# Router work inside the out-projection, gate calls first, and an output made in rows of tokens

### Which function is being tuned?

```python
xp = xp + yp                       # yp = o @ w_nsa_out: the out-projection
hp = rmsnorm(xp, norm_ffn[i])      # x * rsqrt(mean(x * x) + eps) * g
...
def moe(h, w_router, wg, wu, wd):
    logits = (h @ w_router).astype(jnp.float32)
    top_v, top_i = lax.top_k(logits, TOP_K)          # 2 of 8
    wts = jax.nn.softmax(top_v, axis=-1)
    gate = jnp.sum(jax.nn.one_hot(top_i, N_EXPERTS) * wts[..., None], axis=-2)
    acc = jnp.zeros(h.shape, jnp.float32)
    for e in range(N_EXPERTS):
        acc = acc + gate[..., e, None] * swiglu(h, wg[e], wu[e], wd[e])   # 1024 -> 3584 -> 1024
    return acc.astype(h.dtype)
...
y = rmsnorm(xp + moe(hp, ...), norm_final)
```

### What was edited?

- Router in the out-projection: PE no longer norms x before the router. After each chunk of the out-projection VectorE adds it to xT and multiplies it by the norm's weights (xw); PE makes the logits of that chunk, the sum of squares and the turned rows from xw, while the out-projection goes on. The 1/rms of each token (rs3) is applied later: to the difference of the top logits, to Pm of the first item, and to xn after the first gather. The out-projection rotates over 3 banks in place of 4.
- Gate calls first: in each group all gate calls come ahead of the up calls (with three tiles, the third tile's gate and up calls come between). SP can load a gate slot again after the gate calls (mg_ps), ScalarE starts Silu then, and PE waits for the up tile only where it is used.
- Items in the loop gather their own rows by matmuls at their start; the eighth item's rows are no longer fetched and turned during the seventh, and the loop no longer gathers for an item that may not come.
- Output: during the last group of an item in the loop PE puts x, turned to rows of tokens, into six PSUM banks; after the loop it adds the last item's result to it there, and ScalarE and VectorE norm it in rows. The last scatter, the final norm and the turning after it are gone. The stores are four (88 rows each, the last split).

The diff, cut:

```diff
-                    sp.wait_ge((mgu_ps, mgu_ps, mdn_ps)[kind], i * NG + (g + 1))
+                    sp.wait_ge((mg_ps, mgu_ps, mdn_ps)[kind], i * NG + (g + 1))
...
-            for i in range(LOOP0):
+            for i in range(LOOP0 - 1):
                 fetch_rows(i, ITEM_TILES[i + 1])
+            gp.wait_ge(xe_ps, LOOP0)
+            gp.dma_start(xg[0:TT, :], bc(norm_final, 0, TT)).then_inc(xg_in, 16)
...
+            def after_out(c):
+
+                pe.wait_ge(xw_ready, c + 1)
+                if c == 0:
+                    pe.wait_ge(router_in, 16)
+                for j in range(NTC):
+                    last = mm(banks[0:TT, 7, NE * j:NE * (j + 1)], xw[:, c, j * TT:(j + 1) * TT], router[:, c, :],
+                              start=(c == 0 and j == 0), stop=(c == NC - 1), skip_group_check=True)
+                if c == NC - 1:
+                    last.then_inc(lg_ps, 1)
+                pe.wait_ge(sq_ready, NC * 3 + c + 1)
+                last = mm(banks[:, 0, 0:T], ones, sq[:, c], start=(c == 0), stop=(c == NC - 1))
+                if c == NC - 1:
+                    last.then_inc(ms_ready, 1)
+                if c == 4:
+                    pe.wait_ge(xn_act, 3)
+                for j in range(NTC):
+                    last = tr(banks[0:TT, 1 + j, (c % 4) * P:(c % 4 + 1) * P], xw[:, c, j * TT:(j + 1) * TT], ident)
+                if c % 4 == 3:
+                    last.then_inc(xn_ps, 1)
+
             for c in range(NC):
-                if c >= 4:
-                    pe.wait_ge(wo_added, c - 3)
+                if c >= 3:
+                    pe.wait_ge(wo_added, c - 2)
                 for m in range(8):
                     a, g = divmod(m, GQA)
-                    last = mm(banks[:, 4 + c % 4, 0:T],
+                    last = mm(banks[:, 4 + c % 3, 0:T],
                               slot_view((O_TILE0 + a) % NSLOT, "down")[:, g, c * P:(c + 1) * P], hT[:, m],
                               start=(m == 0), stop=(m == 7))
                 last.then_inc(wo_ps, 1)
-            norm_sums(3)
-            pe.wait_ge(wo_added, 7)
-            keep_clock(5, 6)
-
-
-            for c in range(NC):
-                h_chunk(3, c)
-            pe.wait_ge(router_in, 16)
+                if c:
+                    after_out(c - 1)
+            after_out(NC - 1)
+            pe.wait_ge(rms_ready, 4)
             for j in range(NTC):
-                for c in range(NC):
-                    last = mm(banks[0:TT, 6, NE * j:NE * (j + 1)], hT[:, c, j * TT:(j + 1) * TT], router[:, c, :],
-                              start=(c == 0), stop=(c == NC - 1))
-            last.then_inc(lg_ps, 1)
-            for w in range(6):
-                j, hf = divmod(w, 2)
-                for c in range(4):
-                    last = tr(banks[0:TT, w, c * P:(c + 1) * P], hT[:, 4 * hf + c, j * TT:(j + 1) * TT], ident)
-                last.then_inc(xn_ps, 1)
-
-            keep_clock(2, 7)
+                last = tr(banks[0:TT, 0, j * P:(j + 1) * P], rms[:, j * TT:(j + 1) * TT], ident)
+            last.then_inc(rt_ps, 1)
+
+            keep_clock(2, 4)
...
-            keep_clock(4, 7)
-            pe.wait_ge(xn_act, 3)
-            pe.wait_ge(xn_dve, 3)
+            keep_clock(2, 4)
+            pe.wait_ge(xn_act, 5)
+            pe.wait_ge(xn_dve, 1)
             pe.wait_ge(P_ready, 1)
             gather(ITEM_TILES[0])
-            keep_clock(3, 7)
...
-                for c in range(NC):
-                    for n in range(4 * nt):
-                        kind, k = ((0, n), (1, n - 4), (0, n - 4), (1, n - 6))[0 if n < 4 else 1 if n < 8 else 2 if n < 10 else 3]
-                        if c == 0 and n == 4:
-                            wait_expert_tile(pe, i, MOE_ORDER.index((1, g)))
-                        t, h = divmod(k, 2)
-                        rows, at = (gate_at, up_at)[kind](k)
-                        last = mm(banks[rows, 2 * kind + g % 2, at], xe[:, c, CT * t:CT * (t + 1)],
-                                  (wg, wu)[kind][:, c, 256 * h:256 * (h + 1)],
-                                  start=(c == 0 and k < 4), stop=(c == NC - 1), skip_group_check=True)
-                last.then_inc(mgu_ps, 1)
+
+                def quads(calls, mark=None):
+
+                    for c in range(NC):
+                        for kind, k in calls:
+                            t, h = divmod(k, 2)
+                            rows, at = (gate_at, up_at)[kind](k)
+                            last = mm(banks[rows, 2 * kind + g % 2, at], xe[:, c, CT * t:CT * (t + 1)],
+                                      (wg, wu)[kind][:, c, 256 * h:256 * (h + 1)],
+                                      start=(c == 0 and (kind, k) in BANK_STARTS[nt]), stop=(c == NC - 1),
+                                      skip_group_check=True)
+                            if c == NC - 1 and (kind, k) == mark:
+                                last.then_inc(mg_ps, 1)
+                    return last
+
+                quads([(0, k) for k in range(4)], mark=(0, 3) if nt == 2 else None)
+                wait_expert_tile(pe, i, MOE_ORDER.index((1, g)))
+                if nt == 3:
+                    quads([(0, 4), (0, 5), (1, 4), (1, 5)], mark=(0, 5))
+                quads([(1, k) for k in range(4)]).then_inc(mgu_ps, 1)
...
+            Y_BANKS = (0, 1, 2, 3, 5, 6)
+
+            def rows_of_x(*order):
+
+                for w in order:
+                    j, hf = divmod(w, 2)
+                    for c in range(4):
+                        mm(banks[0:TT, Y_BANKS[w], c * P:(c + 1) * P], xT[:, 4 * hf + c, j * TT:(j + 1) * TT], ident,
+                           start=(c == 0), stop=(c == 3), skip_group_check=True)
+
             def item(i, first, nt, before, after):
+                if not isinstance(i, int):
+                    pe.wait_ge(mhid, i * (2 * NG))
+                    pe.wait_ge(P_ready, i + 1)
+                    gather(nt)
                 for g in range(NG):
                     item_up(i, first, g, nt)
+                    if g == 1:
+                        pe.wait_ge(G_ready, i + 1)
+                    if g == NG - 1 and not isinstance(i, int):
+                        rows_of_x(1, 3, 4)
+                        pe.wait_ge(mhid, i * (2 * NG) + 2 * NG)
+                        rows_of_x(0, 2)
                     if g:
                         item_down(i, first, g - 1, nt)
                     elif not first:
                         scatter(i - 1, before)
                     item_turn(i, first, g, nt, after)
-                if isinstance(i, int):
+                if after:
                     turn_rows(i, after)
-                    pe.wait_ge(G_ready, i + 1)
-                else:
-                    pe.wait_ge(G_ready, i + 1)
-                    pe.wait_ge(P_ready, i + 2)
-                    gather(after)
                 for j in range(NTC):
                     last = tr(banks[0:CT * nt, 7, j * TT:(j + 1) * TT], Gm[0:TT, j, 0:CT * nt], ident[0:TT, 0:TT])
                 last.then_inc(gt_ps, 1)
+                if not isinstance(i, int):
+                    pe.wait_ge(mt_sb, i * NG + NG)
+                    rows_of_x(5)
                 item_down(i, first, NG - 1, nt)
 
             for i in range(LOOP0):
-                item(i, i == 0, ITEM_TILES[i], ITEM_TILES[i - 1], ITEM_TILES[i + 1])
+                item(i, i == 0, ITEM_TILES[i], ITEM_TILES[i - 1], ITEM_TILES[i + 1] if i + 1 < LOOP0 else 0)
             pe.wait_ge(table_ready, 1)
             count = pe.value_load(n_items[0:1, 0:1], min_val=NE, max_val=MAXI)
             with pe.Fori(LOOP0, count) as i:
-                item(i, False, LT, NT, LT)
-            scatter(count - 1, LT)
-
-
-            norm_sums(4)
-            keep_clock(6, 7)
-            for w in (0, 2, 4, 1, 3, 5):
+                item(i, False, LT, NT, 0)
+
+
+            pe.wait_ge(gt_sb, count)
+            pe.wait_ge(yn_sb, count)
+            for w in range(6):
                 j, hf = divmod(w, 2)
-                rows = P if j < 2 else TS
-                if j == 0:
-                    h_chunk(4, 4 * hf + 3)
-                for c in range(4):
-                    last = tr(banks[0:rows, w, c * P:(c + 1) * P], hT[:, 4 * hf + c, j * P:j * P + rows], ident)
-                last.then_inc(yt_ps, 1)
-
+                mm(banks[0:TT, Y_BANKS[w], :], GT[0:CT * LT, j * TT:(j + 1) * TT],
+                   ynat[0:CT * LT, 512 * hf:512 * (hf + 1)], start=False, stop=True, skip_group_check=True
+                   ).then_inc(yt_ps, 1)
...
-            norm(3, wo_added)
-            for w in range(0, 6, 2):
-                act.wait_ge(xn_ps, w + 1)
-                nc.scalar.copy(xn[0:TT, w // 2, 0:512], banks[0:TT, w, :]).then_inc(xn_act, 1)
+            def rows_out(hf, j):
+
+                nc.scalar.copy(xn[0:TT, j, 512 * hf:512 * (hf + 1)], banks[0:TT, 1 + j, :]).then_inc(xn_act, 1)
+
+            for c in range(NC):
+                act.wait_ge(wo_added, c + 1)
```

(129 more changed lines are left out.)

### Where does the old version spend its time?

How to read it: one execution, slowest core, us unless ns; L and a number is a source line. 1 busy time by engine, 2 the same in 40 slices (tenths; PEclk the granted TensorE clock), 3 DMA queues, 4 the chain that set the end, 5 groups by cost and what they waited for, 6 DMA issues and landing times.

```text
span 1597.7 us, 40009 instructions
## 1 busy us (share of the span) xinstructions
PE 1519.5 (95%) x18053; PEld 1005.6 (63%) x18053; DVE 333.0 (21%) x816; ACT 222.3 (14%) x561; POOL 19.9 (1%) x34
## 2 busy tenths in 40 slices
PE   6999999999998999999998999999987999999978
PEld 4887787877875557655654555655644556556535
DVE  4212122222146962300100100100100100100103
ACT  2100000001034641100101001100101001001102
POOL 1000000000000000000000000000000000000000
PEclk9999999999999999999999999999989999999989
DMA  9478664446325748299999999999999999999991
GB/s 342 152 299 304 237 231 179 171 147 211 105 91 187 181 131 306 86 355 390 391 385 394 392 384 389 370 383 388 393 387 393 387 383 383 367 386 389 391 396 54
DMA packets 213291, 475.01 MB, mean 297 GB/s; under 512 B 9554, under 2 KB 35330, under 8 KB 212857
## 3 DMA queue, kind: packets, MB, share of 16 engines
q1 hardware_dynamic: 211105, 466.83, 79.4%
q0 software_dynamic: 2016, 5.63, 1.2%
HBM read 468.54 MB, written 12.71 MB: 301 GB/s over the span
## 4 chain that ended last, share of the span: by engine, by line
PE 81%; DMA 7%; SPq 6%; DVE 3%; issue 1%; ACT 1%; DVEq 0%; ACTq 0%
PE banks L1089 28%; PE banks L687 13%; PE banks L1127 13%; PE banks L703 6%; DMA ring<-in_w_moe_up 6%; SPq L505 6%; PE banks L750 5%; PE banks L1002 2%; PE banks L831 2%; PE banks L602 1%; PE banks L668 1%; PE banks L1100 1%; PE banks L1142 1%; PE banks L951 1%; PE banks L612 1%
## 5 line engine op out<-in xcount | busy, mean ns | idle before, releaser
L1089 PE MATMUL banks<-ring,arena 128*32 128x256 f32 x9408 | 545.3, 392 | 38.9 <-DMA ring<-in_w_moe_up 37.4
L1089 PEld LDWEIGHTS banks<-ring,arena 128*32 128x32 f32 x9408 | 305.4, 113 | 259.7 <-DMA ring<-in_w_moe_up 42.7
L1127 PE MATMUL banks<-ring,arena 128*32 128x256 f32 x4704 | 265.3, 380 | 0.0
L1127 PEld LDWEIGHTS banks<-ring,arena 128*32 128x32 f32 x4704 | 151.1, 110 | 102.7 <-issue 1.4
L687 PE MATMUL banks<-hT,ring 128*128 128x264 f32 x896 | 202.5, 387 | 0.6 <-DVE hT L1368 0.6
L687 PEld LDWEIGHTS banks<-hT,ring 128*128 128x128 f32 x896 | 169.2, 190 | 38.2 <-issue 5.6
L1831 DVE TENSOR_TENSOR arena<-arena,banks 64x256 f32<-64x256 f32 x56 | 23.8, 424 | 785.8 <-ACT arena L1331 785.8
L703 PE MATMUL banks<-arena,ring 128*128 128x264 f32 x448 | 101.4, 387 | 0.0
L1330 ACT ACTIVATE arena<-banks 64x256 f32<-64x256 f32 x56 | 21.1, 376 | 546.3 <-PE banks L1089 546.3
L703 PEld LDWEIGHTS banks<-arena,ring 128*128 128x128 f32 x448 | 84.6, 190 | 19.2 <-issue 5.0
L750 PE MATMUL banks<-hT,ring 128*128 128x264 f32 x256 | 59.0, 394 | 3.1 <-DVE hT L1368 3.1
(11 more groups left out here) (293 smaller groups left out, 939.8 us busy)
## 6 DMA issues: line engine op xcount, KB each, us to landing
ring<-in_w_moe_gate SPq DMA_DIRECT2D x56, 2048.0 KB, 19.3
ring<-in_w_moe_up SPq DMA_DIRECT2D x56, 2048.0 KB, 16.0
ring<-in_w_moe_down SPq DMA_DIRECT2D x56, 2048.0 KB, 18.9
arena<-in_cache_kv SPq DMA_DIRECT2D x64, 256.0 KB, 7.4
ring<-in_cache_kv SPq DMA_DIRECT2D x128, 128.0 KB, 2.2
ring<-in_w_ffn_gate SPq DMA_DIRECT2D x7, 2048.0 KB, 12.8
ring<-in_w_ffn_up SPq DMA_DIRECT2D x7, 2048.0 KB, 12.4
ring<-in_w_ffn_down SPq DMA_DIRECT2D x7, 2048.0 KB, 13.8
```

The source lines that it names most:

```text
L1089: last = mm(banks[rows, 2 * kind + g % 2, at], xe[:, c, CT * t:CT * (t + 1)], (wg, wu)[kind][:, c, 256 * h:256 * (h + 1)], start=(c == 0 a ...
L1127: last = mm(banks[CT * q:CT * (q + 1), 4 + place // 2, 256 * (place % 2):256 * (place % 2 + 1)], hidden(g, s, t), w[:, s, 256 * h:256 * (h ...
```

### What were the times without the change?

| what | value |
| --- | --- |
| time, median of 3 (lowest to highest) | 1597.05 us (1594.49 to 1599.11) |
| the profiled execution: its own time, its span | 1599.57 us, 1597.7 us |
| granted clock of TensorE, mean | 0.972 |
| PE, PEld, DVE, ACT busy, share of the span | 95%, 63%, 21%, 14% |
| memory read, written | 468.54 MB, 12.71 MB |
| chain that ended last, by engine | PE 81%, DMA 7%, SP's queue 6%, DVE 3% |
| last store issued, from the span's start | 1594.05 us |

### Faster or slower?

The edit saved 1.7% of the run time.

The changed kernel takes 1570.11 us (median of 4, 1567.39 to 1571.54) against 1596.05 us before, measured beside it: a ratio of 0.9833 (95% interval 0.9812 to 0.9854), 26 us less, twice the 13 us that were forecast, and outside the range. The profiled execution took 1570.54 us, its span is 1567.9 us.

What follows compares the result with a forecast made beforehand. The prediction took the weight stream and TensorE as nearly balanced, so the stream's start, early slot release and what follows the last tile matter. 2.5 + 5 - 3 + 0.3 + 8 made about 13 us less: 1584 us, range 1575 to 1592.

Steps and rivals of the forecast that it cites:

- the head: From the out-projection to the experts: the experts start 2 to 3 us earlier, minus a short stall at the bank reuse.
- the stream: Expert weight loading: gate slots released earlier, Silu starting under the up calls and later up-tile waits give 5 us, fuller loading.
- 0.3: After the last weight tile: the useless gather of 5.75 us goes, nearly cancelled by 5.5 us for putting x into PSUM.
- the tail: From the last scatter's start to the end: 12 us of passes, norm work and store replace 20.1 us, 8 us less.
- the last item's gather: At the last item's start: adds about 5.8 us plus copies, less eight turned rows; with PE idle time, counted as 3 us.
- the router's calls and the turns: TensorE work before the experts: kept at 6.17 and 5.18 us, the latter moved mostly from behind the logits to ahead of them.
- the interleaving: Router calls within the out-projection: keeps their TensorE work and removes the wait for the norm, about 6 us.
- The weight stage's slices: Profile slices from the first expert on, read as 367 to 397 GB/s, with weight loading and TensorE nearly balanced.
- The earlier release: Gate slots in the expert groups: released some 3.5 us earlier out of 10.5.
- Putting x into PSUM: Near the end: costs about as much as 48 short matmuls, 5.5 us.
- the 20.1 us from the last scatter on: Replaced by twelve 512-column passes, about 5.5 us, 3 us of square, root and scaling, and 3.6 us of store: 12 us.
- The way to a time no faster: Near 1597 us if the last item's gather stopped weight loading, the router stalled on small copies and the final squares queued.

### Why was the prediction wrong?

The main cause of the outcome: the weight stream of the experts, from the first ring slot loaded again to the last transfer issued, runs at the rate of its transfers (384 to 387 GB/s from 680 to 1540 us in all eight kernels), and nothing in the change made it shorter: 875.25 us before, 875.77 after, 874.0 to 880.5 in six other kernels. The change starts it 16 us sooner after the start of the out-projection and takes 11 us from what follows its last issue. Put in alone, the router part gave 10.4 us, gate calls first 8.2 and the output part 6.5, together 25.1 of the measured 26 (by the ratios 21.5 of 26.7).

The forecast was 2.5 for the head, 5 for the stream, 0.3 and 8 for the tail, less 3 for the last item's gather: 12.8 us. The profiles give 12.4 for the head, 6.1 for gate calls first (3.4 ahead of the stream and 2.7 behind it), 8.2 for the tail and a loss of 0.5 in the stream: 26.2 us.

- Head, forecast 2 to 3 us. This step failed most: the stretch from the out-projection to the experts fell by 12.4 us (65.34 to 52.91), and the router part alone took 10.4 us off the time. The forecast carried the router's calls and the turns over at 6.17 and 5.18 us, but these were durations mostly at half clock (granted 0.60 and 0.50 in those stretches); between the wide calls of the out-projection, at 1.00, they take 3.2 and 2.6 us, which is 5.5 us less. Not all of that is the clock: back to back at 1.00, with two more filler calls ahead of them (matmuls whose result is not used, there to keep PE busy), the router's calls still took 3.90 us; why they are shorter between wide calls stays open.
- The forecast of the head also left out the five filler calls which the change removes around the first gather: they stood on the path, 4.2 us where, with two more fillers ahead of the router in both kernels, they alone were cut (62.1 to 57.9 us), 4.3 us in the rows of the chain where they were put back into the router part. With the router behind the norm as before, two fillers more ahead of it and five fewer around the gather took 9.3 us off the time, which the times do not tell from the 10.4 us of the router part. Putting them back lengthened the stretch but does not show in the time (a ratio of 0.9942 to the kernel before with them and without).
- What is left of the 12.4 us is 2.6 us, about what was forecast for the interleaving, but by luck. The wait for the norm fell from 6.0 to 1.1 us, and the stall at the bank reuse took 2.55 us back. The forecast had instead set the turns, as work that had lain hidden under VectorE's choice of experts, against the wait. They were not hidden: their 5.18 us stand in the chain before, and after the change the gather starts 6.75 us behind the logits without waiting for VectorE, against 12.06 us before.
- The 12.4 us are also one pair of profiles. The head of before took 65.34 and 65.33 us in two profiles and 62.10 us in a third with the same head code, where the clock fell later; against that one the change saves 9.2 us.
- The out-projection was read as 24.48 us. That row was cut by the edge of the window; it takes 28.72 us. Its end was right, so the sum did not suffer. The weight stage's slices, read as 367 to 397 GB/s, are 355 to 396.
- Stream, forecast 5 us for a fuller stream. The mechanism was wrong: with gate calls first alone the stream took 874.0 us, and the waits for weights rose from 38 to 53 us in all. What gate calls first gave, 8.2 us, came at the stream's two ends: its first slot is loaded again 3.5 us sooner, and behind the last up tile lies half a group less. The earlier release, 3.5 us out of 10.5, was forecast rightly.
- The last item's own gather, 3 us. With the output part alone it thinned the stream from 392 to 208 GB/s behind it and that kernel's stream was 5 us longer; in the whole change the rate stayed at 345 to 397 GB/s and it cost nothing to be seen. That the earlier release of gate slots bridges it there is argued, not shown.
- Tail, 8 us, was right, and term by term: with the output part alone, the way from the last up tile's arrival to the end fell by 8.2 us, from 44.35 to 36.16. Putting x into PSUM took 5.6 us (forecast 5.5), and what stands in place of the 20.1 us from the last scatter on took 12.75 us (forecast 12).
- The way to a time no faster, that the gather stops the stream and the head stalls on small copies, was seen only in part: one stall of 2.55 us at the bank reuse, and the 5 us of the gather with the output part alone.

### What carries over to other kernels?

Where a stream of fixed length follows a serial head, measure three things apart: when the stream can start, how long it is, what follows its last transfer. In these runs time saved in the first or the last came through to the result, within the spread of the runs; what was gained in the middle, a faster clock and more slack for PE, did not. Before a duration is carried over to a new place, look at the granted clock it was measured at. Calls that only fill time can lie on the path themselves, so look for them in the chain and count them when a change removes them. A stretch that is compared in one pair of profiles should be looked up in every other profile with the same code.

### What did the runs show of the hardware?

With no idle time ahead of them (0.03 us), 48 matmul records of 8 columns and the turns behind them brought the granted clock from 1.00 to 0.50, with PE shown busy all along. The same records in groups of six between wide calls left it at 1.00 for 32.5 us in the changed kernel; with the router part and all its fillers it fell to 0.50 once (622 to 625 us), behind the stall of the copies, and a chunk of wide calls took 5.00 us in place of 3.56. The Trainium skill, "TensorE: Matmul & The Clock Gate", Part 1, has a gate with two levels set by how busy the engine has recently been. The traces agree on the two levels (1.00 and 0.50), and show one fall in a stretch in which the profile has PE busy for all of its time.

The stream's 161 transfers of 2.097 MB, issued in 875.3 us, are 386 GB/s. The Trainium skill, "HBM Reference", Specifications (TRN2), gives about 358 GB/s as a core's share and about 425 for a core that streams alone. The measured rate lies between the two, and this kernel runs on one core.
